# Expert weights of chunks 96 to 127 cast into the rings in the first pass, scratch in pairs, gate exponents on ScalarE, sample key from token tiles

## The edit

- The scratch holds pairs of chunks, 128 rows of 4 KB with 128 bytes of padding behind each; U and V rings become three pairs instead of five chunks.
- Pairs 48 to 63 (chunks 96 to 127) are not cast in the first stage. In the first pass of the second stage GpSimd's queue casts them from f32 straight into the rings, and SyncE's queue then stores each from the ring to the scratch for the later passes.
- The first stage casts 1.5 times 4 chunks of U and of V an item instead of 8 chunks of each.
- The gate exponents are an Exp on ScalarE, in items 7, 10, 13 and 15 of the first stage and at step 26 of a window in the second; GpSimd's powers go.
- The new key and value of the sample tokens are kept in tiles of their own; their score, weight and product are computed there in token rows, and row 0 of the cached weights is set to zero.
- The copy of the cached keys and values to the output moves from item 6 to windows 5 and 7 of the second stage.
- From the fifth routed block on, scores are loaded into two buffers instead of four.

```diff
-NR, LAG = 5, 2
+NRP, LAG = 3, 2
+PAIRS = NCH // 2
+DIRECT = 48
+ROW = 2048 + 64
...
+EXPONENTS = (7, 10, 13)
...
-    UTs = nc.dram_tensor("UTs", [NCH, 128, 1024], BF16, kind="Internal").ap()
+    UTs = nc.dram_tensor("UTs", [PAIRS, 128, ROW], BF16, kind="Internal").ap()
...
+            def load_u(q):
+                if q < DIRECT:
+                    sp.wait_ge(s[f"UTs_cast{q // 16}"], 128)
+                if DIRECT <= q - NRP < PAIRS:
+                    sp.wait_ge(s[f"U_keep{q % NRP}"], 16 * keeps(q - NRP))
+                if DIRECT + PAIRS <= q < 2 * PAIRS:
+                    sp.wait_ge(s[f"U_keep{(q - PAIRS) % NRP}"], 16 * keeps(q - PAIRS))
+                if q >= NRP:
+                    sp.wait_ge(s["act_ps"], 2 * (q - NRP) + 2)
+                sp.dma_start(out=UTb[q % NRP][:, :, :].rearrange("p c x -> p (c x)"), in_=UTs[q % PAIRS, :, 0:2048]).then_inc(s[f"U_ld{q % NRP}"], 16)
...
+            def keep_u(q):
+                sp.wait_ge(*arrived(s, "U", q))
+                sp.dma_start(out=UTs[q, :, 0:2048], in_=UTb[q % NRP][:, :, :].rearrange("p c x -> p (c x)")).then_inc(s[f"U_keep{q % NRP}"], 16)
...
-                if i == 6:
-                    sp.dma_start(out=nk_s[:, 0:127, :], in_=ck[:, 1:128, :]).then_inc(s["ks_st"], 16)
-                    sp.dma_start(out=nv_s[:, 0:127, :], in_=cv[:, 1:128, :]).then_inc(s["ks_st"], 16)
...
-                    sp.wait_ge(s["ks_st2"], 32)
-                    sp.wait_ge(s["kv_all"], 32)
-                    sp.dma_start(out=KSj[0:1, :, :], in_=nk_s[:, 127:128, :].rearrange("b j c -> j b c")).then_inc(s["kv_ld"], 16)
-                    sp.dma_start(out=VSj[0:1, :, :], in_=nv_s[:, 127:128, :].rearrange("b j c -> j b c")).then_inc(s["kv_ld"], 16)
...
-                if n >= NR:
-                    load_u(n)
-                    load_v(n)
+                q = n // 2
+                if n % 2 == 0:
+                    if DIRECT <= q - 1 < PAIRS:
+                        keep_u(q - 1)
+                    if NRP <= q and not DIRECT <= q < PAIRS:
+                        load_u(q)
+                else:
+                    if DIRECT <= q - 1 < PAIRS:
+                        keep_v(q - 1)
+                    if NRP <= q and not DIRECT <= q < PAIRS:
+                        load_v(q)
...
+            def cast_u(q):
+                if DIRECT <= q - NRP:
+                    pool.wait_ge(s[f"U_keep{q % NRP}"], 16 * ((q - NRP - DIRECT) // NRP + 1))
+                pool.wait_ge(s["act_ps"], 2 * (q - NRP) + 2)
+                pool.dma_start(out=UTb[q % NRP][:, :, :].rearrange("p c x -> p (c x)"), in_=UT_d[q]).then_inc(s[f"U_cast{q % NRP}"], 16)
...
-            for p in range(3, len(ORDER)):
-                power(p)
+            for q in range(DIRECT, PAIRS):
+                cast_u(q)
+                cast_v(q)
...
+            def gate_exponents(p):
+                n = sub_rows(ORDER[p])
+                act.wait_ge(s["Gd"], p + 1)
+                act.activation(out=Ge[0:n, :], in_=Gd[0:n, :], func=AF.Exp).then_inc(s["Ge"], 1)
...
                 if kind == SAMPLE:
-                    v.wait_ge(s["kv_ld"], 32)
+                    v.wait_ge(s["kv_all"], 32)
+                    v.wait_ge(s["qks"], each(i))
+                    v.tensor_tensor(out=pv[0:Pn, :].rearrange("p (s j d) -> p s j d", s=2, j=4), in0=qs[0:Pn, :].rearrange("p (j s d) -> p s j d", j=4, s=2),
+                                    in1=ks[0:Pn, :].rearrange("p (s d) -> p s d", s=2).unsqueeze(2).to_broadcast([Pn, 2, 4, 64]), op=ALU.mult).then_inc(s["pn"], 1)
```

More of the change, by code:

```diff
@@ L105, with score_buffer, score_loads, before_in_buffer @@
 LEAD_PARTS = (2, 0, 2, 2)
+EXPONENTS = (7, 10, 13)
 FILL = dict([(i, 1 + i % 2) for i in range(5, NT + 1)] + [(NT + 1, 2)])
+def score_buffer(p, u):
+    return u if p < 4 else u % 2
+def score_loads(p, u):
+    return p + 1 if p < 4 else 4 + 2 * (p - 4) + u // 2 + 1
+def before_in_buffer(p, u):
+    if p < 4:
+        return 4 * (p - 1) + u + 1
+    if u >= 2:
+        return 4 * p + u - 1
+    return 4 * (p - 1) + (u + 1 if p == 4 else u + 3)
+def keeps(q):
+    return len([x for x in range(DIRECT, PAIRS) if x <= q and x % NRP == q % NRP])
+def arrived(s, matrix, q):
+    if DIRECT <= q < PAIRS:
+        return s[f"{matrix}_cast{q % NRP}"], 16 * keeps(q)
+    return s[f"{matrix}_ld{q % NRP}"], 16 * (q // NRP + 1 - keeps(q))
 class Sems:
@@ L179, in build_nc @@
     wsT_d = din("wsT", [128, 8, 128])
-    UT_d = din("UT", [NCH, 128, 1024])
-    V_d = din("Vv", [NCH, 128, 1024])
+    UT_d = din("UT", [NCH // 2, 128, 2048])
+    V_d = din("Vv", [NCH // 2, 128, 2048])
     y_p = dout("y_p", [TPC, 1024])
@@ L249, in build_nc @@
         T.update(t)
[L250 to L253, removed]
+        t, o = place(nc, o, [("UTb0", [128, 2, 1024], BF16), ("XTr", [128, 8, 768], BF16), ("UTb2", [128, 2, 1024], BF16), ("Vb1", [128, 2, 1024], BF16)])
         T.update(t)
         assert o <= o_small
+        t, _ = place(nc, o_e + 4096, [("UTb1", [128, 2, 1024], BF16)])
+        T.update(t)
         t, o = place(nc, o_small, [(f"{x}b{i}", [128, 8, 128], BF16) for x in "AB" for i in range(2)] + [
@@ L259, in build_nc @@
         assert o <= o_wt, (o, o_wt)
-        t, o = place(nc, max(o_wt + 131072, o_end - 9716), [("hb", [128, 1024], F32), ("Vb2", [128, 1024], BF16), ("Vb4", [128, 1024], BF16)])
+        t, o = place(nc, max(o_wt + 131072, o_end - 9716), [("hb", [128, 1024], F32), ("Vb2", [128, 2, 1024], BF16)])
         T.update(t)
-        t, o = place(nc, max(o, o_end), [("Vb1", [128, 1024], BF16), ("UTb2", [128, 1024], BF16)])
+        t, _ = place(nc, max(o, o_end), [("knew", [128, 128], F32), ("vnew", [128, 128], F32), ("pnew", [128, 8], F32), ("pv", [128, 512], F32)])
+        T.update(t)
+        t, o = place(nc, max(o, o_end), [("Vb0", [128, 2, 1024], BF16)])
         T.update(t)
@@ L276, in build_nc @@
         wqT = [T[f"wqT{i}"] for i in range(4)]
-        KSj, VSj, KSb, KTs, VSa, PTs, OsT = (T[k] for k in ("KSj", "VSj", "KSb", "KTs", "VSa", "PTs", "OsT"))
+        KSj, VSj, KSb, KTs, VSa, PTs, OsT, knew, vnew, pnew, pv = (T[k] for k in ("KSj", "VSj", "KSb", "KTs", "VSa", "PTs", "OsT", "knew", "vnew", "pnew", "pv"))
         WT, WS, XTr, hb = (T[k] for k in ("WT", "WS", "XTr", "hb"))
-        UTb, Vb, HT = [T[f"UTb{i}"] for i in range(NR)], [T[f"Vb{i}"] for i in range(NR)], [T[f"HT{i}"] for i in range(3)]
+        UTb, Vb, HT = [T[f"UTb{i}"] for i in range(NRP)], [T[f"Vb{i}"] for i in range(NRP)], [T[f"HT{i}"] for i in range(3)]
         Ab, Bb, Sb = [T[f"Ab{i}"] for i in range(2)], [T[f"Bb{i}"] for i in range(2)], [T[f"Sb{i}"] for i in range(4)]
@@ L298, in build_nc @@
         F1b = F1[:, :].bitcast(BF16)
-        s = Sems(nc, top, [f"{x}_cast{q}" for x in ("UTs", "Vs") for q in range(4)] + [f"{x}_ld{i}" for x in ("U", "V") for i in range(NR)] + [f"S_ld{i}" for i in range(4)] + [f"XT_ld{i}" for i in range(4)] + [
+        s = Sems(nc, top, [f"{x}_cast{q}" for x in ("UTs", "Vs") for q in range(3)] + [f"{x}_{y}{i}" for y in ("keep", "cast") for x in ("U", "V") for i in range(NRP)] + [f"{x}_ld{i}" for x in ("U", "V") for i in range(NRP)] + [f"S_ld{i}" for i in range(4)] + [f"XT_ld{i}" for i in range(4)] + [
             "consts0", "consts", "early", "win0", "win1", "win2", "win3", "wout", "in_ld0", "in_ld1", "in_ld2", "in_ld3", "y_st0", "y_st1",
             "wq0", "wq1", "wq2", "wq3", "skT", "wc_ps", "wc_outA", "wc_outD", "R_ps", "R_out", "S_st", "XT_st",
-            "nkp_st", "ks_st", "ks_st2", "kv_all", "kv_ld", "ngv_st",
+            "nkp_st", "ks_st", "kv_all", "ngv_st", "kvnew", "pn", "pn_ex", "pt0",
             "setup_d", "setup_a", "x_sq", "x_rms", "fd", "xn", "xnT_ps", "xnT", "kv_ps", "q_ps", "u_ps", "gv_ps",
@@ L344, in load_scores @@
             def load_scores(p, u):
-                m = ORDER[p]
+                m, b = ORDER[p], score_buffer(p, u)
                 if p >= 1:
-                    sp.wait_ge(s["S_used"], 4 * (p - 1) + u + 1)
-                sp.dma_start(out=Sb[u][0:sub_rows(m), :], in_=Ss[128 * m:128 * m + sub_rows(m), u * 512:(u + 1) * 512]).then_inc(s[f"S_ld{u}"], 16)
+                    sp.wait_ge(s["S_used"], before_in_buffer(p, u))
+                sp.dma_start(out=Sb[b][0:sub_rows(m), :], in_=Ss[128 * m:128 * m + sub_rows(m), u * 512:(u + 1) * 512]).then_inc(s[f"S_ld{b}"], 16)
             def load_xt(m):
@@ new lines, in load_v @@
+            def load_v(q):
+                if q < DIRECT:
+                    sp.wait_ge(s[f"Vs_cast{q // 16}"], 128)
+                if DIRECT <= q - NRP < PAIRS:
+                    sp.wait_ge(s[f"V_keep{q % NRP}"], 16 * keeps(q - NRP))
+                if DIRECT + PAIRS <= q < 2 * PAIRS:
+                    sp.wait_ge(s[f"V_keep{(q - PAIRS) % NRP}"], 16 * keeps(q - PAIRS))
+                if q >= NRP:
+                    sp.wait_ge(s["mm2"], 2 * (q - NRP) + 2)
```

(98 more changed lines are left out.)

36 lines of the change are left out of this document (10 added, 26 removed).

## The program it belongs to

```python
# mixer: windowed attention and spatial gating over 128-row blocks
h = x + concat(rms(attn), rms(gm)) @ w_out
# PEER, 128^2 single-neuron experts, 8 heads, top 16
s = einsum('nhpc,hpkc->nhpk', xn @ w_query, sub_keys)
s_top, i_top = top_k(s, 16)
best, idx = top_k(s_top[:, :, 0, :, None] + s_top[:, :, 1, None, :], 16)
g = softmax(best)
act = gelu(expert_u[expert] . xn)
y = h + sum(g * act * expert_v[expert])
# sample tokens: the attention sees 127 cached keys and the new one
new_k_sample = concat([cache_k, k])[:, -128:]
```

## The kernel as it stood

| what | value |
|---|---|
| time, median of 3 runs (lowest to highest) | 3215.65 us (3059.41 to 3432.5) |
| the profiled execution | 3057.12 us, core spans 3018.3 to 3055.6 us |
| PE, DVE, ACT, POOL busy | 2499.2, 1645.0, 923.9, 395.6 us |
| U loads, V loads (SyncE queue) | 768 each of 256 KB, 3.9 and 3.6 us to landing |
| casts of U, of V (GpSimd queue) | 32 each of 1024 KB, 29.0 and 35.8 us to landing |
| PE idle before L737, released by a U load | 21.2 us |
| a power on POOL (L491) | 20779 ns, x17 |
| a Gelu on ACT (L964) / a table load on ACT | 458 ns / 1283 ns |
| DVE waiting for the sample values to come back (L1101) | 35.4 us, once |

### Its profile

How to read it: one execution, slowest core, us unless ns; L and a number is a source line. 1 busy time by engine, 2 the same in 40 slices (tenths; PEclk the granted TensorE clock), 3 DMA queues, 4 the chain that set the end, 5 groups by cost and what they waited for, 6 DMA issues and landing times.

```text
span 3055.6 us, 51947 instructions; the slowest of 8 cores (3018.3 to 3055.6 us)
## 1 busy us (share of the span) xinstructions
PE 2499.2 (82%) x15144; PEld 1349.3 (44%) x15144; DVE 1645.0 (54%) x4908; ACT 923.9 (30%) x1905; POOL 395.6 (13%) x103
## 2 busy tenths in 40 slices
PE   3626463464546789999999999999999999999998
PEld 1312221222222456555555555555555555555543
DVE  3423563656565777755756656667557554331111
ACT  2413332333333433323323323233223333231111
POOL 1000020303020022202112022022022020000000
PEclk7657676676767799999999999999999999999999
DMA  9899888788862588766766667677667666666778
GB/s 176 124 131 125 147 116 114 139 128 146 126 120 68 169 262 269 210 207 210 215 205 215 207 202 222 205 208 220 198 213 218 207 197 198 207 202 208 223 227 266
DMA packets 288844, 569.40 MB, mean 186 GB/s; under 512 B 60672, under 2 KB 65984, under 8 KB 283920
## 3 DMA queue, kind: packets, MB, share of 16 engines
q1 hardware_dynamic: 279472, 488.49, 52.4%
q0 software_dynamic: 9104, 77.60, 20.9%
HBM read 605.27 MB, written 107.48 MB: 233 GB/s over the span
## 4 chain that ended last, share of the span: by engine, by line
PE 74%; DVE 8%; DMA 6%; issue 5%; ACT 5%; another core or an unknown queue 1%; SPq 1%; DVEq 0%; ACTq 0%; POOL 0%; POOLq 0%
PE p_T L737 28%; PE p_O L763 10%; PE p_M L763 9%; PE p_T L763 4%; PE p_F L763 4%; PE p_F L531 4%; PE p_F L693 4%; PE p_M L680 3%; DMA s_UTb<-UTs 3%; PE p_M L595 2%; PE p_T L595 2%; DMA s_win_b<-win 1%; PE p_T L525 1%; ACT L837 1%
## 5 line engine op out<-in xcount | busy, mean ns | idle before, releaser
L737 PE MATMUL p_T<-s_XTr,s_UTb 128*128 128x384 bf16 (+3 forms) x6144 | 1023.5, 310 | 24.4 <-DMA s_UTb<-UTs 21.2
L964 ACT ACTIVATE s_HT<-p_T 128x384 bf16<-128x384 f32 (+3 forms) x768 | 351.5, 458 | 1425.1 <-PE p_T L737 1425.1
L737 PEld LDWEIGHTS p_T<-s_XTr,s_UTb 128*128 128x128 bf16 x6144 | 581.3, 98 | 455.3 <-issue 51.3
L1345 DVE TENSOR_TENSOR s_HT<-s_HT,s_WT 128x128 bf16<-128x128 bf16 (+2 forms) x1024 | 274.0, 288 | 709.3 <-ACT s_HT L964 708.9
L491 POOL TENSOR_TENSOR s_Ge<-s_iotaf,s_Gd 128x128 f32<-128x128 f32 (+1 forms) x17 | 353.2, 20779 | 1411.9 <-DVE s_Gd L1260 1411.9
L763 PE MATMUL p_O<-s_Vb,s_HT 128*128 128x512 bf16 x1536 | 459.4, 381 | 3.0 <-DVE s_hb L1310 3.0
L763 PE MATMUL p_M<-s_Vb,s_HT 128*128 128x512 bf16 x1280 | 416.9, 379 | 2.5 <-DVE s_hb L1310 2.5
L903 ACT CAST s_WT<-p_F 128x512 bf16<-128x512 f32 x512 | 295.5, 580 | 12.0 <-PE p_F L693 11.7
L763 PE MATMUL p_F<-s_Vb,s_HT 128*128 128x512 bf16 x640 | 242.5, 379 | 2.5 <-DVE s_hb L1310 2.5
L763 PE MATMUL p_T<-s_Vb,s_HT 128*128 128x512 bf16 x640 | 242.6, 379 | 0.0
L525 PE MATMUL p_T<-s_identb,s_xn_b 128*128 128x128 bf16 (+1 forms) x280 | 33.7, 296 | 225.0 <-DVE s_xn_b L986 114.4
(11 more groups left out here) (173 smaller groups left out, 2120.4 us busy)
## 6 DMA issues: line engine op xcount, KB each, us to landing
s_UTb<-UTs SPq DMA_DIRECT2D x768, 256.0 KB, 3.9
s_Vb<-Vs SPq DMA_DIRECT2D x768, 256.0 KB, 3.6
UTs<-UT POOLq DMA_DIRECT2D x32, 1024.0 KB, 29.0
Vs<-Vv POOLq DMA_DIRECT2D x32, 1024.0 KB, 35.8
Ss<-s_Sst SPq DMA_DIRECT2D x16, 1024.0 KB, 5.6
s_Sb<-Ss SPq DMA_DIRECT2D x64, 256.0 KB, 4.6
s_xt<-xp SPq DMA_DIRECT2D x17, 512.0 KB, 6.2
y_p<-s_ht SPq DMA_DIRECT2D x16, 512.0 KB, 6.8
```

Of the source, the lines that this page charges most:

```text
L737: mm = pe.matmul(A[:, c0:c1], lhsT=UTb[n % NR][:, dc * 128:(dc + 1) * 128], rhs=XTr[:, dc, base + c0:base + c1], start=(dc == 0), stop=(dc ...
L964: act.activation(out=HT[n % 3][:, c0:c1], in_=A[:, c0:c1], func=AF.Gelu).then_inc(s["gelu"], 1)
L1345: last = v.tensor_tensor(out=hv, in0=hv, in1=WT[:, s0:s1, n % NCH, :], op=ALU.mult)
```

## On the chip

Change in run time: +0.33%.

| | before | after |
|---|---|---|
| median of 20 runs, us | 3054.97 | 3064.37 |
| profiled execution, us | 3057.12 | 3056.82 |
| core spans in it, us | 3018.3 to 3055.6 | 3043.1 to 3054.9 |
| mean of the eight core spans | 3034.9 | 3050.1 |

The ratio is 1.0033, 95% interval 1.0018 to 1.0049: slower by a third of a per cent, well inside 2%. In some executions of a kernel one die or both ran at a lower granted clock and the time was longer, up to 3432.5 us; medians are over all executions, while ratios and times of a single execution leave these out. The two profiled executions happen to be equal in time; the mean over the cores shows the loss better, 15 us.

The account below looks back on a forecast made before the run. The prediction took the first stage as bound by a chain of short steps and the second by TensorE. It summed 3057 - 55 - 10 + 6 + 85 = 3083, called 3080 us, range 3015 to 3140.

Parts of the forecast that it names:

- The term for the direct casts: Second stage, chunks 96 to 127: 16 cast pairs make the stretch DMA-bound, losing 67 to 110 us, taken as 85.
- Taking a quarter of the casts away gives almost nothing by itself: First stage: bound by a chain of short steps, not its casts, so a quarter fewer gives almost nothing.
- The first stage came out near the forecast: First stage: gains 55 us in two places, the sample key and value and the 23.4 us at 491 us.
- The 23 us at 491 us: First stage: 23.4 us gained where ScalarE waited for a score store behind the cache copy that moves away.
- The sample key and value: First stage: their way through DRAM goes, gaining 35.4 us of VectorE standing still less about 4 us of new operations.
- Larger rows: DMA-heavy start, 0.86 busy: larger rows may ease it by 10 us.
- The Exps: Thirteen Exps among the Gelus, with two table loads of 1.28 us each, cost about 0.5 us apiece, 6 us.
- Slower by 140 us: Direct casts take 8.6 us, stores do not overlap them, TensorE's clock falls: 3135 us; no chance of its own given.
- The other rival, about 3000 us: Direct casts fit into the idle 0.31 of DMA, giving about 3000 us; no chance of its own given.

## Afterwards

### Why the prediction was off in size

**The main cause.** The change gives the first stage 52 us (mean of the cores) and takes 64 us where chunks 96 to 127 are cast into the rings, plus 7 us for the Exps. With only the direct casts undone, all 64 pairs being cast in the first stage, the stretch from step 98 to 128 fell from 147.6 to 84.1 us and the kernel took 3032.58 us, 0.9934 of the kernel before. It did not get the full 64 us, because the first stage then lost 33 us again. So the direct casts cost 64 - 33 = 31 us net, and the rest of the change gains 16 to 20 us (3019.2 us in the mean of the core spans without them, 3034.9 before, 3050.1 with them; 20 us by the ratio 0.9934). The loss is the traffic: with the stores from the rings left out those steps took 98.9 us, and with as many bytes stored from a tile that no cast writes, so that no cast waited for a store, 148.7 us.

**Forecast and outcome.** The forecast was no change within 2%, 3080 us or 23 us more than the profiled execution of before, in a range of 3015 to 3140 us. The median after is 3064.37 us: in the range and in the right direction, but 9.4 us more than before and not 23. The size was wrong by more than half. The term for the direct casts was too high by 21 us and carries that miss, and one step, that the number of casts does not matter to the first stage, was wrong.

**The direct casts: mechanism right, price too high.** The stretch was forecast to become DMA-bound and to lose 67 to 110 us, taken as 85. It became DMA-bound (DMA share 0.70 before, 1.01 after) and lost 64 us. A pair of U and V was priced at 9.7 to 12.4 us; it took 9.9 us. The upper end came from the mean price of the software queue over the span, mostly casts from DRAM to DRAM: 8.6 us for a cast pair. By the packets of the stretch (426 ns for 4 KB written) a cast pair took 6.8 us of the 16 engines and its stores 2.8 us. The lower end, from the first 60 us, where casts land in SBUF too, was the right row. This term was 21 us too high. The mean of the core spans rose 15 us where the sum gave 26, since the gains came out about 8 us smaller (57 of 65 us) and the Exps over 1 us dearer.

**"Taking a quarter of the casts away gives almost nothing by itself": wrong.** This step failed. With all pairs cast in the first stage and everything else as changed, the first Gelu of the second stage came at 993 instead of 959 us. Casts do not appear in the chain as casts. They appear as the sample item's score store of 128 KB that lands after 32 to 42 us, by core, instead of about 4, with VectorE waiting 38.5 us for scores on the slowest core. That store followed one of 1024 packets of 32 bytes in the same queue, and while casts were pending the engines took about one packet of that queue (466 in 16 us) for one of the casts' queue (461). The earlier sample item brought this about: its scores were now stored at 263 us, while casts landed until 304 us. In the kernel before they were stored at 310 us, when the casts issued so far landed at 311 us, and that took 3.5 us.

**The first stage came out near the forecast by luck.** Forecast were 55 us, measured 52 in the mean of the cores: 34.5 us from the sample item, 5 us in the next stalled interval (item 5 to 6, 53 to 48 us), which the forecast had at nothing, and 13 instead of 23 us in the one after (item 8 to 9). With the number of casts left as it was, the gain is 18 us (1011 to 993 us).

**The 23 us at 491 us: right on the slowest core only, and the reason not borne out.** They were put down to the copies of the caches. With the copies put back into the changed kernel alone the interval stayed at 53.1 us; with the casts alone put back it stayed at 52.5 to 53.1 us. In the kernel before, the copies had landed 72 us before the late score store was issued, and that store shared the engines with casts in packets of 32 KB, about one packet for one (124 against 121 in 25 us). Which part of the change ended this stall was not shown. It cost core 1 25 us, the mean core 13, and three of the eight cores nothing. This is most of the reason why the slowest core gained 70 us in the first stage and the mean core 52.

**The sample key and value: right.** Forecast about 31 us, 35.4 us of VectorE standing still less 4 us of new work; the stretch that holds the sample attention went from 89.1 to 55.9 us on core 1, 33.2 us. The two transfers through DRAM, 19.77 and 17.69 us of the chain, are gone from it. No run put them back.

**Larger rows: somewhat too high.** Forecast 10 us, of which at most 7 came. Steps 0 to 86 got 3.0 us shorter in the mean, from 180.5 to 177.5 us, and steps 640 to 767 4.3 us, from 293.4 to 289.1 us. A 4 KB packet took 201 ns, two of 2 KB 214 ns. No run put the short rows back, so these 7 us are not shown to be theirs.

**The Exps: mechanism right, a little too low.** Forecast 6 us for thirteen, 0.5 us each. With the powers back on GpSimd steps 134 to 640 took 1409.7 instead of 1417.0 us, 7.3 us for the ten Exps there, 0.7 us each. A table load took 1283 ns and each Exp brought two. The Trainium skill, ScalarE: Activation LUTs, section "What ACT_TABLE_LOAD costs", gives about 1283 ns for a load, which the trace agrees with. By that section the Trainium skill gives about 2.66 us for a switch with its drain; here the next instruction started 0.02 us after a load had ended, so the measurement, 1.28 us a switch, decides. ScalarE was busy for a third of the time there and had slack in its step: the step with the Exp took 4.10 us and the next 2.24 us, where a full step takes 2.82 us.

**The rivals that did not come.** Slower by 140 us was tied to stores that do not overlap the casts and to a falling clock. The mean granted clock did fall, to 0.86 in the stretch. But stores and casts together cost 9.9 us a pair, and TensorE was waiting for data anyhow: with the stores away the clock was 0.97 and the stretch 98.9 us. The other rival, about 3000 us, needed casts that fit into the idle share of the DMA engines. Even the casts without their stores kept the engines at 0.99 and took 6.6 us a pair against the 5.6 us of TensorE.

### What to carry to other kernels

Traffic moved from a stage that is bound by a chain into one that is bound by TensorE costs what does not fit under TensorE's time, and that is to be worked out per step: here TensorE needed 5.6 us for a pair and the DMA engines 9.9 us. Bulk casts that never stand in the chain can still be what a small transfer in the chain waits behind. So before "the casts are off the path" is believed, look at how long the loads and stores on the path take to land, at their longest and not at their median, and at how many packets they and those in front of them in their queue are cut into. And price a transfer by rows of the same kind, with the same source and destination.

### What the runs showed of the hardware

- A cast on GpSimd's queue took less when it ended in SBUF than in DRAM: 426 ns against 556 ns of one DMA engine per 4 KB written, both in packets of 4 KB on core 1 of the changed kernel (424 to 437 against 494 to 556 ns by core). The traffic beside them was not the same, so the destination is not isolated. With the casts into the rings and little else the 16 engines moved 175 GB/s at a share of 0.99.
- In two stretches with both queues pending, the 16 engines took about as many packets of one as of the other. With all casts in the first stage it was 466 of the hardware queue, nearly all of 32 bytes, against 461 of the casts' queue, nearly all of 4 KB, in 16 us. In the kernel before it was 124 against 121 in 25 us, those of the casts' queue of 32 KB or 4 bytes.
- So a store of 32 KB in 1024 packets of 32 bytes, and the 128 KB score store behind it, landed after 42 us on the slowest core with casts pending, and after about 4 us without.
- The same score store of 1 MB, in one execution of one kernel, landed after 23 to 25 us on three cores and after 42 to 53 us on five.
